# High and low activations side by side, and 512-column products in the feed-forward projections

### What is the reference?

```python
def conv_glu(x, w_gate_up, conv_ffn, w_down):          # first block
    gu = x @ w_gate_up
    gate, up = jnp.split(gu, 2, axis=-1)
    gate = causal_dwconv(gate, conv_ffn)
    return (jax.nn.silu(gate) * up) @ w_down

def conv_ffn(h, w_up, conv_w, w_down):                  # second block
    S = h.shape[1]
    u = h @ w_up
    up = jnp.pad(u, ((0, 0), (CONV_WIDTH - 1, 0), (0, 0)))
    c = conv_w[0] * up[:, 0:S]
    for j in range(1, CONV_WIDTH):
        c = c + conv_w[j] * up[:, j:j + S]
    gate, val = jnp.split(c, 2, axis=-1)
    return (jax.nn.silu(gate) * val) @ w_down
```

### What does the change do?

The high and low parts of the normalised activations become the two halves of one buffer, `x2`, with `xh` and `xl` as views of it. From the second pair on, the up half of the first feed-forward and both halves of the second take the two-product form: high weights by both parts in one product of 512 columns, low weights by the high part in one of 256. The gate half of the first feed-forward, with 258 columns, and the first pair of each stay with three products. The right half of each bank then holds a sum of its own, so ScalarE copies it to a new buffer (`ups`), and VectorE adds it to the left half in one instruction and scales by `rstd` in a second, where before one instruction did the scaling out of PSUM. ScalarE's copy stands behind one chunk's high part after the end of the group. The moving operand and the bank are given as two-dimensional views, in the down projections too, where a flattened view stood.

```diff
 
 
         h = region("h", [P, KT, L], 0)
-        xh = region("xh", [P, KT, L], 17408, F32R)
-        xl = region("xl", [P, KT, L], 34816, F32R)
+        x2 = region("x2", [P, KT, 2, L], 17408, F32R)
+        xh, xl = x2[:, :, 0], x2[:, :, 1]
         second = region("second", [P, 4, SEQ], 34816)
 
         z = region("z", [P, 28, L + 1], 52224)
...
         hg = region("hg", [P, 4, LG + 2], 152064)
         cc = region("cc", [P, 4, LG], 156224)
         bg = region("bg", [P, 4, LG], 160352)
+        ups = [at("ups0", [P, 4, SEQ], F32, LENT), at("ups1", [P, 4, SEQ], F32, LENT + 16 * SEQ)]
         tt = at("tt", [P, RT, C], F32, LENT)
         tn = at("tn", [P, RT, C], F32, LENT + 4 * RT * C)
         qb = at("qb", [P, RT, C], F32, LENT + 8 * RT * C)
...
                                                          sem("yroot_ready"))
         yn_ready, yg_ready, gup_landed, taps_done = sem("yn_ready"), sem("yg_ready"), sem("gup_landed"), sem("taps_done")
 
+        ups_ready = sem("ups_ready")
         v_turned, vt_ready, q_first = sem("v_turned"), sem("vt_ready"), sem("q_first")
         nsinks_ready, sink_ready, s_ready, sc_ready, p_ready, sum_ready, pn_ready = (
             sem("nsinks_ready"), sem("sink_ready"), sem("s_ready"), sem("sc_ready"), sem("p_ready"), sem("sum_ready"),
...
                     act.wait_ge(av_ready, p + P0 + 1)
                     act.activation(acth[:, bass.ds(p * 4, 4), :], av[:], ACT.Copy).then_inc(act_high, 1)
 
+                def low_halves(p, half):
+
+                    act.wait_ge(chunk_used, p * 16 + (first + 8 + 8 * half))
+                    act.wait_ge(group_read, p * 2 + (G0[name] + half - 1))
+                    act.wait_ge(rstd_ready, SUM[name] + 1)
+                    act.activation(ups[half][:], ps[:, 4 * half:4 * half + 4, SEQ:2 * SEQ], ACT.Copy).then_inc(ups_ready, 1)
+
                 def pair(p):
-                    highs(p * 16 + (first + 12), 3)
+                    highs(p * 16 + (first + 12), 1)
+                    if block2:
+                        low_halves(p, 0)
+                    highs(p * 16 + (first + 13), 2, 1)
                     gated(p)
-                    highs(p * 16 + (first + 15), 9, 3)
+                    highs(p * 16 + (first + 15), 6, 3)
+                    low_halves(p, 1)
+                    highs(p * 16 + (first + 21), 3, 1)
                     activated(p)
                     highs(p * 16 + (first + 24), 4)
 
...
                 P0 = PAIRS if block2 else 0
                 n = TOKENS[name]
 
+                def joined(dst, p, half, t):
+
+                    dve.wait_ge(ups_ready, p * 2 + (PAIRS - 2 + half) if block2 else p)
+                    dve.tensor_tensor(dst, ps[:, 4 * half:4 * half + 4, 0:SEQ], ups[half][:], ALU.add).then_inc(group_read, 1)
+                    dve.wait_ge(group_read, p * 2 + (G0[name] + 1 + half))
+                    dve.tensor_tensor(dst, dst, over(rstd[:, t:t + SEQ], 4), ALU.mult).then_inc(dve_step, 1)
+                    dve.wait_ge(dve_step, steps.add())
+
                 def gated(p):
                     opened = isinstance(p, int) and p == 0
 
...
                     if not (isinstance(p, int) and p + P0 == 0):
                         dve.wait_ge(sg_ready, p + P0)
                     off = 2 if block2 else 0
-                    dve.tensor_tensor(gt[:, :, off:off + n], ps[:, 0:4, 0:n], over(rstd[:, 0:n], 4), ALU.mult).then_inc(group_read, 1)
-                    dve.wait_ge(group_read, p * 2 + (G0[name] + 1))
+                    if block2 and not opened:
+                        joined(gt[:, :, 2:2 + SEQ], p, 0, 0)
+                    else:
+                        dve.tensor_tensor(gt[:, :, off:off + n], ps[:, 0:4, 0:n], over(rstd[:, 0:n], 4), ALU.mult).then_inc(group_read, 1)
+                        dve.wait_ge(group_read, p * 2 + (G0[name] + 1))
                     convolve(cv, p * 4, "conv_ffn2" if block2 else "conv_ffn", 2 * FT if block2 else FT, between,
                              cv_ready)
 
...
                         lows(p * 16 + (first + 21 + x), 1, 1 + x)
 
                     dve.wait_ge(chunk_used, p * 16 + (first + 16))
+                    opened = isinstance(p, int) and p == 0
                     if block2:
-                        dve.tensor_tensor(gt[:, :, 2:2 + SEQ], ps[:, 4:8, 0:SEQ], over(rstd[:, 0:SEQ], 4),
-                                          ALU.mult).then_inc(group_read, 1)
-                        dve.wait_ge(group_read, p * 2 + (G0[name] + 2))
+                        if opened:
+                            dve.tensor_tensor(gt[:, :, 2:2 + SEQ], ps[:, 4:8, 0:SEQ], over(rstd[:, 0:SEQ], 4),
+                                              ALU.mult).then_inc(group_read, 1)
+                            dve.wait_ge(group_read, p * 2 + (G0[name] + 2))
+                        else:
+                            joined(gt[:, :, 2:2 + SEQ], p, 1, 0)
                         convolve(ut, p * 4 + FT, "conv_ffn2", 2 * FT, between)
                         dve.wait_ge(dve_step, steps.n)
                     else:
-                        dve.tensor_tensor(ut[:], ps[:, 4:8, 0:SEQ], over(rstd[:, 2:2 + SEQ], 4), ALU.mult).then_inc(group_read, 1)
-                        dve.wait_ge(group_read, p * 2 + (G0[name] + 2))
+                        if opened:
+                            dve.tensor_tensor(ut[:], ps[:, 4:8, 0:SEQ], over(rstd[:, 2:2 + SEQ], 4), ALU.mult).then_inc(group_read, 1)
+                            dve.wait_ge(group_read, p * 2 + (G0[name] + 2))
+                        else:
+                            joined(ut[:], p, 1, 2)
                         between(0)
                         between(1)
                     dve.wait_ge(sg_ready, p + P0 + 1)
...
                     dve.tensor_tensor(actl[:, bass.ds(p * 4, 4), :], av[:], acth[:, bass.ds(p * 4, 4), :].bitcast(F32),
                                       ALU.subtract).then_inc(act_low, 1)
 
-                per_turn = 11 + (12 if block2 else 0)
+                per_turn = 25 if block2 else 12
                 def pair(p):
                     lows(p * 16 + (first + 12), 1)
                     gated(p)
...
                         for m in range(4):
                             out = ps[:, 4 * parity + m, 0:n]
                             w_high, w_low = wh[:, slot, kk, m * P:(m + 1) * P], wl[:, slot, kk, m * P:(m + 1) * P]
-                            if name in WIDE:
-
-                                pe.matmul(ps[:, 4 * parity + m, :], w_high, hi.rearrange("p s n -> p (s n)"),
-                                          start=(k == 0), stop=False)
+                            if lo is None:
+                                bank_halves = ps[:, 4 * parity + m, :].rearrange("p (s n) -> p s n", s=2)
+                                pe.matmul(bank_halves, w_high, hi, start=(k == 0), stop=False)
                                 last = pe.matmul(out, w_low, hi[:, 0], start=False, stop=(k == 2 * per - 1))
                                 continue
                             pe.matmul(out, w_high, hi, start=(k == 0), stop=False)
...
                 def x_up(k):
                     return (xh[:, k, n - SEQ:n], xl[:, k, n - SEQ:n])
 
+                def x_both(k):
+                    return x2[:, k, :, n - SEQ:n], None
+
                 open_two(name, (x_of(n), x_up), (n, SEQ))
                 with pe.Fori(1, PAIRS) as p:
                     pe.wait_ge(group_read, 2 * p + (r0 - 1))
-                    group(name, 2 * p, 0, x_of(n), n)
+                    group(name, 2 * p, 0, x_of(n) if n > SEQ else x_both, n)
                     pe.wait_ge(group_read, 2 * p + r0)
-                    group(name, 2 * p + 1, 1, x_up, SEQ)
+                    group(name, 2 * p + 1, 1, x_both, SEQ)
 
             def down(name, p0):
```

### What does the profiler show before the change?

How to read it: one execution, slowest core, us unless ns; L and a number is a source line. 1 busy time by engine, 2 the same in 40 slices (tenths; PEclk the granted TensorE clock), 3 DMA queues, 4 the chain that set the end, 5 groups by cost and what they waited for, 6 DMA issues and landing times.

```text
span 2453.8 us, 52588 instructions
## 1 busy us (share of the span) xinstructions
PE 2386.6 (97%) x21088; PEld 2277.7 (93%) x21088; DVE 1521.7 (62%) x1942; ACT 1040.3 (42%) x1291; POOL 167.6 (7%) x197
## 2 busy tenths in 40 slices
PE   7999999999899999999999899998999999999996
PEld 7999999999899999999888799888999999998885
DVE  6577665664765665665444567647777677674444
ACT  5543333334543443443444456645443444444442
POOL 2000000001400000000000220014000000000001
PEclk9999999999999999999999899999999999999998
DMA  7553222335466566566666474354656555666663
GB/s 237 155 165 115 87 82 85 113 123 181 138 194 183 180 183 184 180 182 186 189 188 188 130 256 131 121 173 140 192 180 188 184 185 180 188 187 190 187 188 98
DMA packets 116218, 405.94 MB, mean 165 GB/s; under 512 B 12624, under 2 KB 19760, under 8 KB 115824
## 3 DMA queue, kind: packets, MB, share of 16 engines
q1 hardware_dynamic: 109248, 392.22, 52.2%
q10 hardware_dynamic: 6832, 11.68, 1.4%
HBM read 401.69 MB, written 2.15 MB: 165 GB/s over the span
## 4 chain that ended last, share of the span: by engine, by line
PE 95%; DVE 3%; ACT 1%; issue 0%; ACTq 0%; DVEq 0%
PE ps L1601 18%; PE ps L1602 18%; PE ps L1603 18%; PE ps L1597 15%; PE ps L1599 8%; PE ps L1747 5%; PE ps L1736 2%; PE ps L1737 2%; PE ps L1738 2%; PE ps L1767 1%; PE ps L1950 1%; PE ps L1952 1%; PE ps L1951 1%; PE ps L1657 1%; PE ps L1823 1%; PE ps L1967 1%
## 5 line engine op out<-in xcount | busy, mean ns | idle before, releaser
L890 DVE TENSOR_TENSOR wl<-raw,wh 128x1024 fp32r<-128x1024 f32 x744 | 915.4, 1239 | 767.6 <-ACT wh L523 767.0
L523 ACT ACTIVATE wh<-raw 128x1024 fp32r<-128x1024 f32 x744 | 781.5, 1057 | 1054.8 <-PE ps L1603 575.2
L1601 PE MATMUL ps<-xh,wh 128*128 128x256 f32 (+2 forms) x3456 | 982.3, 284 | 32.5 <-DVE xl L915 31.8
L1602 PE MATMUL ps<-xl,wh 128*128 128x256 f32 (+2 forms) x3456 | 979.5, 283 | 0.0
L1603 PE MATMUL ps<-xh,wl 128*128 128x256 f32 (+2 forms) x3456 | 979.0, 283 | 0.0
L1601 PEld LDWEIGHTS ps<-xh,wh 128*128 128x128 f32 x3456 | 655.9, 190 | 35.0 <-issue 18.4
L1602 PEld LDWEIGHTS ps<-xl,wh 128*128 128x128 f32 x3456 | 657.0, 190 | 0.3
L1603 PEld LDWEIGHTS ps<-xh,wl 128*128 128x128 f32 x3456 | 655.5, 190 | 0.0
L1597 PE MATMUL ps<-act,wh 128*128 128x512 f32 x1408 | 492.9, 393 | 0.0
L1599 PE MATMUL ps<-act,wl 128*128 128x256 f32 x1408 | 392.8, 279 | 0.0
L1597 PEld LDWEIGHTS ps<-act,wh 128*128 128x128 f32 x1408 | 263.8, 187 | 62.8
(11 more groups left out here) (243 smaller groups left out, 2312.5 us busy)
## 6 DMA issues: line engine op xcount, KB each, us to landing
raw<-in_gate_up SPq DMA_DIRECT2D x176, 512.0 KB, 3.7
raw<-in_down SPq DMA_DIRECT2D x176, 512.0 KB, 4.3
raw<-in_up SPq DMA_DIRECT2D x176, 512.0 KB, 3.6
raw<-in_w_in SPq DMA_DIRECT2D x104, 512.0 KB, 3.6
raw<-in_in SPq DMA_DIRECT2D x48, 512.0 KB, 3.6
raw<-in_w_out SPq DMA_DIRECT2D x32, 512.0 KB, 3.9
raw<-in_out SPq DMA_DIRECT2D x32, 512.0 KB, 3.6
bias<-bias_rows ACTq DMA_DIRECT2D x1, 4096.0 KB, 26.1
```

The lines of the kernel that those rows point to most:

```text
L523: act.activation(wh[:, slot], raw[:, slot], ACT.Copy).then_inc(high_ready, 1)
L890: dve.tensor_tensor(wl[:, slot], raw[:, slot], wh[:, slot].bitcast(F32), ALU.subtract).then_inc(low_ready, 1)
L1601: pe.matmul(out, w_high, hi, start=(k == 0), stop=False)
L1602: pe.matmul(out, w_high, lo, start=False, stop=False)
```

### How fast was the old version?

| what | value |
|---|---|
| median of 3 runs | 2456.08 us (2455.39 to 2456.41) |
| profiled execution, its own time | 2455.62 us |
| span of the profiled execution | 2453.8 us |
| mean granted TensorE clock | 0.991 |
| TensorE matmul busy | 2386.6 us (97%) |
| VectorE busy | 1521.7 us (62%) |
| ScalarE busy | 1040.3 us (42%) |
| GpSimd busy | 167.6 us (7%) |
| HBM traffic | 401.69 MB read, 2.15 MB written, mean 165 GB/s |

### Did it help?

New time over old: 0.9983, so close to no change.

The changed kernel takes 2452.34 us (median of 20 runs, 2449.68 to 2454.54) against 2456.24 us before (20 runs): the ratio is 0.9983, with a 95% interval of 0.9977 to 0.9989. It is faster, by 3.9 us where 10.6 us were forecast.

A forecast was written before the change was run, and what follows sets the result against it. The prediction took TensorE to bound the kernel. 1920 merges at some 5.5 ns each save 10.6 us, nearly all of it kept as the added ScalarE and VectorE work stays hidden, giving 2445.5 us, range 2442 to 2453.

The forecast's parts named there:

- TensorE sets the time and isn't idle in these stages: Whole kernel: TensorE holds 95% of the chain of waits; the change was expected to bring it no new wait.
- Merging three products into two saves 5.5 ns, 1920 times: Looped pairs of both feed-forwards: 640 merges in the first, 1280 in the second, 10.6 us saved.
- The layout is free: Activation buffer with high and low parts side by side: the prediction gave this no term.
- ScalarE's copy and VectorE's second pass cost nothing, with 2 us of slack behind the gate half: Each of 30 groups: about 1.06 us of copy and 1.2 us of extra pass, without delaying TensorE.
- The rival, that two pieces with a gap make the 512-column product dearer: Merged products: 11.4 ns lost on each of 1920, giving 2467 us; slower by over 0.2% had chance 0.08.

The follow-up runs named there:

- the changed kernel's second profile: The changed kernel run and profiled once more with nothing altered: 2452.0 us (10 runs), ratio to the kernel before 0.9977.

### Why the prediction missed the size of the gain

The forecast was 2445.5 us (2442 to 2453) from 2456.1, a gain of 10.6 us; measured were 2452.3 us, a gain of 3.9. The time lies inside the range only because the range was wide. Two terms of the sum were wrong: **keeping the high and low parts side by side, which the prediction gave no price, slowed products that stay in the three-product form, by some 3.2 us over the stages; and a merge in the first feed-forward saved 1.7 ns and not 5.5, 2.4 us in all, in the main because its moving operand starts 8 bytes into its row.** With the parts stored apart again and all merges kept the kernel took 2449.5 instead of 2452.0 us. With only that start moved to the row's first column (the wrong tokens for this half, but the same work) it took 2447.8 instead of 2452.0 us; 2.6 of these 4.2 us are not the merge's, as the same move brought the kernel without merges from 2456.9 to 2454.3 us. With the activations stored 6 columns to the right, so that the up half starts 32 bytes into the row and reads the right tokens, the changed kernel took 2444.5 us.

- *TensorE sets the time and isn't idle in these stages.* Right, before and after: the merged products waited 0.9 us in all.
- *Merging three products into two saves 5.5 ns, 1920 times.* This step failed for the 640 merges of the first feed-forward. The 5.5 ns were read from the second, where each operand starts at the row's first column, and were carried over to the first, where the up half starts at column 2. There a merge saved 1.7 ns (three products in 359.7 ns, two in 358.0); with the start at column 0 it saved 4.3 (355.2 to 350.9). So of the 2.4 us that were missing here the start took 1.7. The loop of the first feed-forward, 414.38 us before, took 414.19 us after; over the stage 3.5 us were forecast and 0.2 us came, as the layout's cost in the gate half (1.3 ns for each three products) took most of the rest. For the 1280 merges of the second feed-forward the size was about right. Read from start to start in the kernel before, three products took 355.4 ns, and the two of its down projection 350.0 ns, 5.4 ns less; a merge saved 4.6 ns in one profile and 7.1 ns in another of the same kernel; the loop was 5.3 or 8.3 us shorter, around the 7.0 us forecast for the whole stage.
- *The layout is free.* The prediction gave it no term, and this step failed too. With high and low side by side and no product merged the kernel took 2460.5 instead of 2456.8 us. In the changed kernel the first block's input projection lost 0.8 us by it, the projection into attention 1.4 us, with small pieces between them 2.4 us, and the gate half another 0.8 us (640 times 1.3 ns). Not every product loses: in the kernel with the layout alone the three products of the up half took 359.2 ns, against 359.7 before. Why is open: the new layout puts a high row 1088 bytes from its low row, where 17408 bytes lay between them, and the rows of one part 2176 bytes apart instead of 1088, and no run separates the two.
- *ScalarE's copy and VectorE's second pass cost nothing, with 2 us of slack behind the gate half.* Right: 2.0 us by the timeline of the changed kernel.
- *The rival, that two pieces with a gap make the 512-column product dearer.* It falls. With the start at column 0 the product in two pieces took 230.6 to 233.3 ns, with a gap of 64 bytes, and 232.4 ns with the parts 17408 bytes apart; the one in one piece took 232.5 and 231.7 ns in the two down projections of the kernel before.
- *Not foreseen:* the last 44 us grew by 1.1 us, as TensorE's clock fell earlier. TensorE's windows at the end, of the kernel before and then of the changed kernel's second profile, which is 3.8 us ahead here, show it (us, PE busy, count, granted clock, DMA share, GB/s):

```profile
2425.00:2430.00 5.00, 5.00 (x29) 1.00 0.01 3
2430.00:2435.00 5.00, 1.99 (x8) 1.00 0.00 0
```

```profile
2425.00:2430.00 5.00, 2.54 (x12) 0.92 0.00 0
2430.00:2435.00 5.00, 1.82 (x5) 0.50 0.00 0
```

In the changed kernel TensorE's clock fell during the eight products of the last sum of squares, from 2.4 to 1.2 GHz, and they took 3.21 us; in the kernel before it stayed at 2.4 and they took 1.99 us. All four kernels with merged products show 0.6 to 1.4 us more here, the three without show none. What brings the fall wasn't tested.

The sum, from the changed kernel's second profile: 0.2 us from the projections of the first feed-forward and 5.5 from those of the second (loops and their ends), 0.4 in the short stretch behind the first feed-forward, less 2.4 for the layout in the stages without a merge and 1.1 at the end, is 2.6 us of the 2.8 us between the spans. The changed kernel's first profile has 3 us more gain in the second feed-forward and lost 4.6 us to a fall of the clock near 515 us, at the start of the first block's output projection; without this fall its gain would be 5.7 us. The medians, 3.9 and 4.8 us in the two sessions, lie between 2.8 and 5.7.

The Trainium skill, "SBUF — State Buffer", section "Operand start alignment", states that an fp32 operand must start at a multiple of 4 bytes, as a matter of legality and not of speed. A start at 8 bytes keeps to that, and still costs time in the runs here: 1.5 to 2.4 ns for each 256-column product, 4.8 to 6.4 ns for the 512-column one.

By the Trainium skill, "TensorE: Matmul & The Clock Gate", section "Back-to-back issue gap", an isolated product at full clock is followed by the next after N / 2.4 + 2.5 ns, so that one product fewer saves 2.5 ns; an estimate by it is 1920 times 2.5 = 4.8 us. The traces here have 4.3 to 7.1 ns for a merge at column 0 and 1.7 ns at column 2, less the cost of the layout, so the agreement of that sum with the measured 3.9 to 4.8 us is chance.

### What carries over to other kernels?

When a pace is carried from one stage to another, compare the starts of the operands as well as their sizes: here a start 8 bytes into the row made a 512-column product 2% slower, and a shift of six columns when storing bought more (7.5 us) than the whole change had (3.9 us). A layout change touches every stage that reads the buffer; time it alone, since its cost (here 3.7 us) sits in stages whose products the diff leaves as they were. Before a stage's difference is explained, take a second profile of the same kernel: here a fall of the clock and a second pace moved single stages by 4.6 and 3 us.

### What did the runs show of the hardware?

- The pace of TensorE's fp32r products depends on the moving operand's start. In the up half of the first feed-forward, three products of 256 columns took 355.2 ns from column 0 and 359.7 ns from 8 bytes into the row; a merged one of 512 and one of 256 took 350.9 ns from column 0, 349.3 ns from 32 bytes in and 358.0 ns from 8 bytes in. (The buffers are laid out in multiples of 32 bytes and a row has 1088.)
- The start isn't all that counts. With the high and low parts side by side, three products of 256 columns in the second feed-forward took 357.5 ns, against 355.4 ns with the parts apart, from the same first column.
- A count of blocks of 32 bytes explains part of this. 256 columns touch 32 blocks from column 0 or from 32 bytes in, and 33 from 8 bytes in; 258 columns from column 0 touch 33 as well and took as long (three in 360.0 ns, against 359.7). But 258 columns from 24 bytes in touch 33 too, and with the parts side by side they were faster (358.5 ns) than from column 0 (361.3 ns). So the count was only argued and doesn't fit every number; no run took other starts than 0, 8, 24 and 32 bytes.
- The pair of a 512-column product and one of 256 in the second feed-forward has two paces, 348.3 and 350.8 ns, each steady over the loop of some 400 us; the same program showed either. What chooses is open.
- TensorE's granted clock fell amid the small products near 515 us in one execution and not in the next of the same kernel (0.80 against 1.00 over 510 to 535 us); it cost 4.6 us there.
